# A wide convolution's operand copied from SBUF to SBUF in sixteen pieces, instead of through a tensor in memory

## The chip, the cores and the metric

The kernel runs on all 8 cores of one Trainium2 chip, one launch, the same program on every core; each core has one prompt sequence and 16 decode samples. The metric is device time in microseconds of the slowest core, taken as a median over runs. The cores exchange nothing.

## What is computed

One step of a decoder trunk with two layers, on x (8, 2048, 1024) and 128 single-token samples, in float32 at the outside. What matters here is the second layer:

```python
def odd_layer(h, buf, w_in, b_in, w_dw, b_dw, ln_g, ln_b, w_out, b_out):
    a, a_gate, z = jnp.split(h @ w_in + b_in, 3, axis=-1)
    u = a * jax.nn.sigmoid(a_gate)
    y, new_buf = causal_dwconv(u, buf, w_dw)          # depthwise, width 31, 1024 channels
    y = jax.nn.silu(layernorm(y + b_dw, ln_g, ln_b)) * jax.nn.silu(z)
    return y @ w_out + b_out, new_buf
```

The first layer is a gated linear attention with a short convolution beside it; both layers are preceded by an RMSNorm and added to the residual, and a last RMSNorm ends the trunk. The states of the attention and the last rows of each convolution's input are outputs too.

## The kernel before

The kernel is written by hand per engine: one function for each engine and phase, each a fixed list of instructions, ordered between engines by semaphores alone. `is_full(key)` waits until TensorE has filled a PSUM tile, `is_read(key)` until it has been read out. Phase A (`sp_A`, `pool_A`, `pe_P1`, `pe_P2`, ...) is the first layer, until about 733 us; phase C (`sp_C`, `pool_C`, `pe_C`, `act_C`, `dve_C`) is the second layer.

The wide convolution runs in 8 blocks c of 128 channels:

- `pe_cproj(c, b)` (L871) projects block c in 5 pieces of 416 (the last 400) token columns, 16 matmuls each: "ca" and the gate "cg".
- ScalarE takes the sigmoid of "cg" into `sg` (L1201), and `dve_u(c, b)` (L1530) writes u in bf16 into `uc[c % 2]`, 128 channels x 4 phases x 512: token 4n + r is at [channel, r, n]. For the last piece it also writes the 30 rows that are an output, and the samples' 16.
- The convolution wants another layout, X[c % 2]: partition 32 r + q, group g, column n, for channel 32 g + q. So 4 phases of 32 channels lie on the 128 partitions, and a width of 31 becomes 9 matmuls of 128 x 128 by 512 columns a group, with weights `Wcv` that POOL builds (L576). `pe_conv(g)` (L884) does one of 32 groups, 4 to a block; `pe_stat` (L895) sums the group's mean and square for the LayerNorm.
- Between the two, SyncE moves the block: one DMA (L452) writes `uc` to the internal tensor `ud` in memory, SyncE waits for it to land, and four DMAs (L457), one for each phase r, read it back into X, 32 partitions x 4 groups x 512 elements each.
- ScalarE adds the bias and writes the result to `ystage` (L1211), VectorE casts it for the statistics (`dve_yst`, L1537), and SyncE stores `ystage` to `yd` in memory with four DMAs a block (L461).

TensorE's order in `pe_C` is: projection of block c (5 pieces), then the convolution of block c - 1 (4 groups). After the last projection, four groups of the z projection (`pe_z`, L907) stand in its place ahead of block 7's convolution. After block 0's convolution VectorE also does the samples' taps (`dve_taps_s`, L1551 and L1554).

SyncE's order in `sp_C` is: loads of `wtap`, `row` and `scct` (the samples' convolution state, 1.9 MB), a wait for the attention state's store, `fgbc`, and `ccs` (a copy of 1.8 MB from memory to memory, L448). Then, for each c: wait until "ca" of the block's last piece has been read, the five transfers above, and the four stores of block c - 1. Before it overwrites X[c % 2], SyncE waits until the convolution of block c - 2 is full. In the same stretch POOL's own queue loads `w_z` and `w_oc`. All these transfers are of kind q1 (SyncE's) or q0 (POOL's) in the profile.

Of the kernel before, what the change touches and what calls it, by code (L numbers as in the profile page):

```python
# [8 lines left out]
BF16 = mybir.dt.bfloat16  # L9
# [46 lines left out]
def build_nc():  # L56
    nc = bass.Bass("TRN2", target_bir_lowering=False)
    pe, dve, act, pool, sp = nc.tensor, nc.vector, nc.scalar, nc.gpsimd, nc.sync
# [4 lines left out]
    for name, shape, dt in OUT_SPECS:  # L63
        D[name] = nc.dram_tensor(name, shape, dt, kind="ExternalOutput").ap()
    x1d = nc.dram_tensor("x1d", [TOK + NS, 1024], F32, kind="Internal").ap()
    ud = nc.dram_tensor("ud", [8, 128, 4, 512], BF16, kind="Internal").ap()
    yd = nc.dram_tensor("yd", [128, 8, 4, 512], F32, kind="Internal").ap()

    sems = {}
# [1 line left out]
    def S(name):  # L71
        if name not in sems:
            sems[name] = es.enter_context(nc.semaphore(name))
        return sems[name]

    def sb(name, shape, dt, stack=None):
        return (stack or es).enter_context(nc.sbuf_tensor("sb_" + name, list(shape), dt))
# [124 lines left out]
    X = [sb("X%d" % i, [128, 4, 520], BF16, esC1) for i in range(2)]  # L202
    uc = [sb("uc%d" % i, [128, 4, 512], BF16, esC1) for i in range(2)]
# [156 lines left out]
    def bk(key):  # L360
        return banks[U.of[key][0]]
# [4 lines left out]
    def is_full(key):  # L366
        b, n = U.of[key]
        return full[b], n

    def is_read(key):  # L370
        b, n = U.of[key]
        return read[b], n

    def is_free(key):

        b, n = U.of[key]
        return read[b], n - 1

    def fills(key):
        return full[U.of[key][0]], 1  # L380

    def reads_out(key):
        return read[U.of[key][0]], 1
# [52 lines left out]
    def rows(base, b, p):  # L436

        return base[512 * b:512 * (b + 1), :].rearrange("(i p) d -> p i d", p=4)[p]

    def sp_C():  # L440
        for n in range(2):
            sp.wait_ge(*is_read(("out%d" % n, 15)))
        sp.dma_start(out=wtap[:], in_=D["wtap"]).then_inc(S("wtap_in"), 16)
        sp.dma_start(out=row[:], in_=D["c_row"]).then_inc(S("row_in"), 16)
        sp.dma_start(out=scct[:], in_=D["scct"]).then_inc(S("scct_in"), 16)
        sp.wait_ge(S("out_glap"), 16)
        sp.dma_start(out=fgbc, in_=D["fgbc"]).then_inc(S("fg_in"), 16)
        sp.dma_start(out=D["ccs"][:, 0:29, :], in_=D["scc"][:, 1:30, :]).then_inc(S("out_ccs"), 16)  # L448
        for c in range(9):
            if c < 8:  # L450
                sp.wait_ge(*is_read(("ca", c, 4)))
                sp.dma_start(out=ud[c], in_=uc[c % 2][:]).then_inc(S("u_out%d" % (c % 2)), 16)  # L452
                sp.wait_ge(S("u_out%d" % (c % 2)), 16 * (c // 2 + 1))
                if c >= 2:
                    sp.wait_ge(*is_full(("cy", 4 * c - 5)))
                for r in range(4):
                    sp.dma_start(out=X[c % 2][32 * r:32 * r + 32, :, 8:520], in_=ud[c].rearrange("(g q) r n -> q r g n", g=4)[:, r]).then_inc(S("x_cv%d" % (c % 2)), 16)  # L457
            if c > 0:
                sp.wait_ge(*is_read(("cy", 4 * c - 1)))
                for p in range(4):  # L460
                    sp.dma_start(out=yd.rearrange("(g q) c p n -> q g c p n", g=4)[:, :, c - 1, p, :],  # L461
                                 in_=ystage[(c - 1) % 2][32 * p:32 * p + 32, :, :]).then_inc(S("y_out%d" % ((c - 1) % 2)), 16)
        sp.wait_ge(*is_full(("cg", 7, 4)))
        for i in range(2):
            sp.wait_ge(S("x1_row%d" % i), 256)
        sp.wait_ge(S("xs_row"), 32)
        for q in range(8):
            sp.dma_start(out=xo[q], in_=rows(x1d, q // 4, q % 4)).then_inc(S("xo_row%d" % q), 16)
        for i in range(2):
            sp.wait_ge(S("y_out%d" % i), 64 * 4)  # L470
        sp.wait_ge(S("dve_yss2"), 2)
        sp_y(0)
        sp.wait_ge(*is_read("st0"))
        sp_y(1)
        sp_y(2)
        sp.dma_start(out=xos[:], in_=x1d[TOK:TOK + NS, :]).then_inc(S("xos_in"), 16)
        sp_y(3)
        sp_y(4)
        for i in range(4):
            sp.wait_ge(*is_read(("cT", i)))  # L480
        sp.dma_start(out=D["ccs"][:, 29, :], in_=usTc).then_inc(S("out_ccs"), 16)
        sp.dma_start(out=D["ccp"], in_=ccpb).then_inc(S("out_ccs"), 16)
        for L in range(5, 7):
            sp_y(L)
        for b in range(4):
            if b == 1:
                sp_y(7)
            for p in range(4):
                q = 4 * b + p
                sp.wait_ge(S("dve_fin"), q + 1)  # L490
                sp.dma_start(out=rows(D["y"], b, p), in_=xo[q % 8]).then_inc(S("xo_row%d" % (q % 8)), 16)
            if b == 0:
                sp.wait_ge(S("dve_fins"), 1)
                sp.dma_start(out=D["ys"], in_=xos[:]).then_inc(S("out_ys"), 16)
            if b < 2:
                for p in range(4):
                    q = 4 * b + p
                    sp.wait_ge(S("xo_row%d" % q), 32)
                    sp.dma_start(out=xo[q], in_=rows(x1d, b + 2, p)).then_inc(S("xo_row%d" % q), 16)
        sp.wait_ge(S("out_ccs"), 48)  # L500
        sp.wait_ge(S("out_ys"), 16)
        for q in range(8):
            sp.wait_ge(S("xo_row%d" % q), 64)

    def sp_y(L):

        b, h = divmod(L, 2)
        if L >= 3:
            sp.wait_ge(S("dve_dd"), 4 * (L - 3) + 4)
        sp.dma_start(out=ybl[L % 3][:].rearrange("k c (p n) -> k (c p) n", p=4),  # L510
                     in_=yd[:, 4 * h:4 * h + 4, :, 128 * b:128 * (b + 1)].rearrange("k c p n -> k (c p) n")).then_inc(S("yb_in%d" % (L % 3)), 16)
# [362 lines left out]
    def pe_conv(g):  # L874

        c = g // 4
        key = ("cy", g)
        pe.wait_ge(S("pool_wcv"), g + 1)
        if g % 4 == 0:
            pe.wait_ge(S("x_cv%d" % (c % 2)), 64 * (c // 2 + 1))  # L880
            pe.wait_ge(S("dve_pad"), 2)
        pe.wait_ge(*is_free(key))
        for m in range(9):
            mm = pe.matmul(bk(key)[:], Wcv[g % 8][:, m, :], X[c % 2][:, g % 4, 8 - m:520 - m], start=(m == 0), stop=(m == 8))  # L884
        mm.then_inc(*fills(key))
# [45 lines left out]
    def pe_C():  # L931
        for c in range(9):
            for b in range(5):
                if c == 0 and b in (0, 2):
                    pe_h1(14 + b // 2)
                if c < 8:
                    pe_cproj(c, b)
            if c == 8:
                for i in range(4):
                    pe_z(0, i)  # L940
            for g in range(4 * c - 4, 4 * c):
                if g >= 0:
                    pe_conv(g)
                if g > 0:
                    pe_stat(g - 1)
# [571 lines left out]
    def dve_u(c, b):  # L1517

        k = 5 * c + b
        np_ = 384 if b == 4 else 416  # L1520
        pa = bk(("ca", c, b))
        bias = sm["binc"][:, c:c + 1]
        dve.wait_ge(*is_full(("ca", c, b)))
        dve.wait_ge(*is_read(("cg", c, b)))
        if b == 0 and c >= 2:
            dve.wait_ge(S("u_out%d" % (c % 2)), 16 * (c // 2))
        if b == 4:
            dve.scalar_tensor_tensor(out=ufl[:, c, :], in0=pa[:, 354:384], scalar=bias, in1=sg[k % 2][:, 354:384], op0=ALU.add, op1=ALU.mult).then_inc(S("dve_ufl"), 1)
            dve.scalar_tensor_tensor(out=ufs[:, c, :], in0=pa[:, 384:400], scalar=bias, in1=sg[k % 2][:, 384:400], op0=ALU.add, op1=ALU.mult).then_inc(S("dve_ufs"), 1)
        dve.scalar_tensor_tensor(out=uc[c % 2][:, :, 104 * b:104 * b + np_ // 4], in0=pa[:, :np_].rearrange("k (n p) -> k p n", p=4), scalar=bias,  # L1530
                                 in1=sg[k % 2][:, :np_].rearrange("k (n p) -> k p n", p=4), op0=ALU.add, op1=ALU.mult).then_inc(*reads_out(("ca", c, b)))
# [133 lines left out]

    sp_A()
    sp_C()
    pool_A()
    pool_C()
# [111 lines left out]
```

## Time and profile before

| | |
|---|---|
| time, median of 3 runs | 1189.89 us (1167.07 to 1251.79) |
| the profiled execution's own time | 1167.07 us |
| its span on the slowest core (5) | 1166.0 us; the eight cores 1155.2 to 1166.0 |
| PE busy | 984.8 us, 84% |
| PE weight loads | 499.3 us, 43% |
| DVE, ACT, POOL busy | 47%, 41%, 15% |
| mean granted TensorE clock, core 5 | 0.941 |
| memory read, written | 106.81 MB, 40.63 MB |

The span runs from the first to the last instruction of a core; the time has 1.1 us more around it. Busy time says what an engine did, not what the end waits for: the chain that ended last and the list of waits say that. In the rows below, "PE ps L884 <- DMA sb_X<-ud" means that TensorE's matmuls of line 884 waited for the DMA that writes X from ud. "SPq" is SyncE's queue; the time beside one of its DMAs is that of the issue, not of the transfer. "x4" is four instructions merged into one row; where they are far apart the row's time has the gaps in it.

### The profile page before, as it was taken

The numbers are of one execution on the slowest core, as the hardware profiler recorded it, in microseconds if no ns is written. First come the engines' busy times: TensorE is split into PE (matmuls) and PEld (weight loads), VectorE is DVE, ScalarE is ACT, GpSimd is POOL, SyncE is SP. The second block draws the span as 40 slices with busy tenths as digits, with TensorE's granted clock in tenths as the row PEclk, the third lists the DMA queues.
The fourth block names the chain that finished last, engine by engine and source line by source line (L and its number), as shares of the span: only waits on it lengthen the run. The fifth ranks groups of instructions, "written<-read, shape, count | busy, mean of one in ns | idle before, by whom it ended". The sixth has DMA issues, their size and how long they took to land.

```text
span 1166.0 us, 17492 instructions; the slowest of 8 cores (1155.2 to 1166.0 us)
## 1 busy us (share of the span) xinstructions
PE 984.8 (84%) x5584; PEld 499.3 (43%) x5584; DVE 549.6 (47%) x972; ACT 477.0 (41%) x954; POOL 177.3 (15%) x168
## 2 busy tenths in 40 slices
PE   0378799999899999999999898916999999299876
PEld 0244455555444444545444444502444444044322
DVE  0355565555536555655443444315444431443665
ACT  2244422222346545665544465302233335234462
POOL 1000000000002221220000002142223410321440
PEclk9978899999989999999999999967999999699997
DMA  9431296650123343332111118983222335911345
GB/s 168 111 108 55 38 159 113 114 100 1 33 70 116 123 128 115 128 126 73 39 37 39 39 54 147 200 214 91 73 73 74 103 82 139 255 43 37 123 136 212
DMA packets 52085, 119.29 MB, mean 102 GB/s; under 512 B 6334, under 2 KB 27871, under 8 KB 49917
## 3 DMA queue, kind: packets, MB, share of 16 engines
q1 hardware_dynamic: 42125, 73.95, 21.1%
q0 software_dynamic: 9872, 44.23, 18.8%
q8 instruction: 48, 0.79, 0.3%
q14 instruction: 40, 0.33, 0.1%
HBM read 106.81 MB, written 40.63 MB: 126 GB/s over the span
## 4 chain that ended last, share of the span: by engine, by line
PE 66%; ACT 10%; DMA 7%; DVE 7%; issue 5%; SPq 3%; ACTq 0%; DVEq 0%; POOL 0%; POOLq 0%
PE ps L614 19%; PE ps L655 12%; PE ps L871 7%; PE ps L734 5%; PE ps L724 5%; PE ps L884 4%; PE ps L907 4%; PE ps L928 3%; DMA ud<-sb_uc 3%; SPq L410 2%; DMA sb_ybl<-yd 1%; DMA glap<-sb_rr 1%; DVE sb_yst L1537 1%; DMA sb_c_binc<-binc 1%; ACT sb_om L1066 1%
## 5 line engine op out<-in xcount | busy, mean ns | idle before, releaser
L614 PE MATMUL ps<-sb_hT,sb_Wsc 128*128 128x416 bf16 (+1 forms) x1280 | 231.9, 345 | 1.6 <-DVE sb_hT L1263 1.6
L655 PE MATMUL ps<-sb_rr,sb_hT 128*128 128x512 bf16 (+1 forms) x816 | 190.1, 388 | 0.0
L614 PEld LDWEIGHTS ps<-sb_hT,sb_Wsc 128*128 128x128 bf16 x1280 | 127.4, 100 | 104.6 <-issue 10.6
L871 PE MATMUL ps<-sb_hT,sb_rr 128*128 128x416 bf16 (+1 forms) x640 | 115.5, 342 | 6.8 <-DVE sb_uc L1530 6.8
L655 PEld LDWEIGHTS ps<-sb_rr,sb_hT 128*128 128x128 bf16 (+1 forms) x816 | 79.8, 99 | 93.9 <-issue 12.6
L884 PE MATMUL ps<-sb_X,sb_Wcv 128*128 128x512 bf16 x288 | 69.9, 390 | 28.7 <-DMA sb_X<-ud 28.7
L576 POOL TENSOR_TENSOR sb_Wcv<-sb_eye,sb_wtap 128x1152 bf16<-128x1152 f32 x32 | 67.8, 2124 | 135.0 <-PE ps L884 115.0
L871 PEld LDWEIGHTS ps<-sb_hT,sb_rr 128*128 128x128 bf16 x640 | 63.1, 99 | 58.2 <-issue 11.2
L907 PE MATMUL ps<-sb_hT,sb_rr 128*128 128x512 bf16 x256 | 61.1, 399 | 29.1 <-DVE sb_szs L1642 16.6
L1537 DVE CAST sb_yst<-sb_ystage 128x512 bf16<-128x512 f32 x32 | 41.8, 1306 | 73.9 <-ACT sb_ystage L1211 73.9
L599 PE MATMUL ps<-sb_identb,sb_xn 128*128 128x128 bf16 (+1 forms) x136 | 16.4, 296 | 64.2 <-DVE sb_xn L1258 38.9
L1101 ACT ACTIVATE sb_xn<-sb_xt 128x1024 bf16<-128x1024 f32 x16 | 16.9, 1057 | 128.2 <-PE ps L747 104.8
L588 POOL TENSOR_TENSOR sb_ycT<-sb_sl,sb_szc 128x512 bf16<-128x512 f32 x32 | 44.3, 1391 | 153.2 <-ACT sb_sl L1177 131.2
L1530 DVE SCALAR_TENSOR_TENSOR sb_uc<-ps,sb_c_binc,sb_sg 128x416 bf16<-128x416 f32 (+1 forms) x40 | 37.4, 940 | 58.3 <-ACT sb_sg L1201 58.3
L724 PE MATMUL ps<-sb_Wob,sb_yT 128*128 128x512 bf16 (+1 forms) x272 | 64.3, 379 | 0.0
L928 PE MATMUL ps<-sb_rr,sb_ycT 128*128 128x512 bf16 x256 | 63.4, 392 | 0.0
L1201 ACT ACTIVATE sb_sg<-ps,sb_c_binc 128x416 f32<-128x416 f32 (+1 forms) x40 | 24.2, 605 | 95.3 <-PE ps L871 95.2
L734 PE MATMUL ps<-sb_rr,sb_omTf 128*128 128x512 bf16 x256 | 57.9, 379 | 0.0
L884 PEld LDWEIGHTS ps<-sb_X,sb_Wcv 128*128 128x128 bf16 x288 | 28.7, 100 | 64.4 <-issue 32.8
L1005 ACT COPY sb_rr<-ps 128x416 f32<-128x416 f32 (+1 forms) x40 | 20.1, 503 | 84.6 <-PE ps L614 84.6
L1288 DVE SCALAR_TENSOR_TENSOR sb_tb<-sb_ub,sb_c_wsT,sb_tb 128x416 f32<-128x416 f32 (+1 forms) x40 | 25.8, 645 | 61.2 <-ACT sb_tb L1009 61.2
L1007 ACT ACTIVATE sb_szb<-ps 128x416 f32<-128x416 f32 (+1 forms) x40 | 20.6, 515 | 78.6 <-PE ps L614 78.5
(224 smaller groups left out, 1360.5 us busy)
## 6 DMA issues: line engine op xcount, KB each, us to landing
sb_xr<-x SPq DMA_DIRECT2D x16, 512.0 KB, 4.9
sb_Wsc<-w_sc POOLq DMA_DIRECT2D x8, 1024.0 KB, 11.7
sb_xt<-x SPq DMA_DIRECT2D x16, 512.0 KB, 3.8
sb_s0r<-sgla POOLq DMA_DIRECT2D x32, 256.0 KB, 3.3
glas<-sb_s0r POOLq DMA_DIRECT2D x32, 256.0 KB, 3.1
x1d<-sb_xt SPq DMA_DIRECT2D x16, 512.0 KB, 2.7
yd<-sb_ystage SPq DMA_DIRECT2D x32, 256.0 KB, 3.7
sb_rr<-x1d SPq DMA_DIRECT2D x16, 512.0 KB, 7.4
```

Source lines behind the costliest of these rows:

```text
L576: pool.tensor_tensor(out=Wcv[g % 8][:].rearrange("k m (p c) -> k (m p) c", p=4), in0=eye32[:].rearrange("k (o c) -> k o c", o=1).broadcast ...
L588: pool.tensor_tensor(out=ycT[b % 2][:, c, :], in0=sl[k % 2][:], in1=szc[c][:], op=ALU.mult).then_inc(S("pool_ycT"), 1)
L614: mm = pe.matmul(bk(key)[:, :n], Wsc[c % 3][:, kc, g, :], hT[:, kc, 416 * b:416 * b + n], start=(kc == 0), stop=(kc == 7))
L655: mm = pe.matmul(bk((nm, t))[:nt(t), :], hT[:, kc, col0(t):col0(t) + nt(t)], WG[nm][:, kc, :], start=(kc == 0), stop=(kc == 7))
L724: pe.matmul(bk(key)[:nt(t), :], yT[:, c, col0(t):col0(t) + nt(t)], Wob[:, c, n * 512:(n + 1) * 512], start=(c == 0), stop=False)
L734: mm = pe.matmul(bk(key)[:ntok, :], src[:, kc * ntok:(kc + 1) * ntok], Wot[:, kc, n * 512:(n + 1) * 512], start=False, stop=(kc == 7))
L871: mm = pe.matmul(bk(key)[:, :n], Wab[c][:, kc, g, :], hT[:, kc, 416 * b:416 * b + n], start=(kc == 0), stop=(kc == 7))
L884: mm = pe.matmul(bk(key)[:], Wcv[g % 8][:, m, :], X[c % 2][:, g % 4, 8 - m:520 - m], start=(m == 0), stop=(m == 8))
L907: mm = pe.matmul(bk(key)[:], Wz[:, c, kc, :], hT[:, kc, 512 * b:512 * (b + 1)], start=(kc == 0), stop=(kc == 7))
L928: mm = pe.matmul(bk(key)[:ntok, :], lhs[:, c, :], Woc[:, c, n * 512:(n + 1) * 512], start=False, stop=(c == 7))
L1530: dve.scalar_tensor_tensor(out=uc[c % 2][:, :, 104 * b:104 * b + np_ // 4], in0=pa[:, :np_].rearrange("k (n p) -> k p n", p=4), scalar=bia ...
L1537: dve.tensor_copy(out=yst[g % 2][:, 0, :], in_=ystage[(g // 4) % 2][:, g % 4, :]).then_inc(S("dve_yst"), 1)
```

## The change

The internal tensor `ud` is gone. For each block, SyncE issues sixteen DMAs from `uc` straight to X, one for each channel group g and phase r: 32 partitions x 512 elements, 32 KB, in rows of 1 KB. They have no wait of their own between them; the waits ahead of them (the block's last piece read, the convolution of block c - 2 full) stay. Each counts 16, so TensorE waits for 256 a block on `x_cv` where it waited for 64. VectorE, before it overwrites `uc[c % 2]` in block c, waits for the sixteen transfers of block c - 2 (`x_cv`) where it waited for the store to `ud` (`u_out`).

```diff
--- before.py
+++ after.py
@@ -63,7 +63,6 @@
     for name, shape, dt in OUT_SPECS:
         D[name] = nc.dram_tensor(name, shape, dt, kind="ExternalOutput").ap()
     x1d = nc.dram_tensor("x1d", [TOK + NS, 1024], F32, kind="Internal").ap()
-    ud = nc.dram_tensor("ud", [8, 128, 4, 512], BF16, kind="Internal").ap()
     yd = nc.dram_tensor("yd", [128, 8, 4, 512], F32, kind="Internal").ap()
 
     sems = {}
@@ -449,12 +448,11 @@
         for c in range(9):
             if c < 8:
                 sp.wait_ge(*is_read(("ca", c, 4)))
-                sp.dma_start(out=ud[c], in_=uc[c % 2][:]).then_inc(S("u_out%d" % (c % 2)), 16)
-                sp.wait_ge(S("u_out%d" % (c % 2)), 16 * (c // 2 + 1))
                 if c >= 2:
                     sp.wait_ge(*is_full(("cy", 4 * c - 5)))
-                for r in range(4):
-                    sp.dma_start(out=X[c % 2][32 * r:32 * r + 32, :, 8:520], in_=ud[c].rearrange("(g q) r n -> q r g n", g=4)[:, r]).then_inc(S("x_cv%d" % (c % 2)), 16)
+                for g in range(4):
+                    for r in range(4):
+                        sp.dma_start(out=X[c % 2][32 * r:32 * r + 32, g, 8:520], in_=uc[c % 2][32 * g:32 * g + 32, r, :]).then_inc(S("x_cv%d" % (c % 2)), 16)
             if c > 0:
                 sp.wait_ge(*is_read(("cy", 4 * c - 1)))
                 for p in range(4):
@@ -877,7 +875,7 @@
         key = ("cy", g)
         pe.wait_ge(S("pool_wcv"), g + 1)
         if g % 4 == 0:
-            pe.wait_ge(S("x_cv%d" % (c % 2)), 64 * (c // 2 + 1))
+            pe.wait_ge(S("x_cv%d" % (c % 2)), 256 * (c // 2 + 1))
             pe.wait_ge(S("dve_pad"), 2)
         pe.wait_ge(*is_free(key))
         for m in range(9):
@@ -1523,7 +1521,7 @@
         dve.wait_ge(*is_full(("ca", c, b)))
         dve.wait_ge(*is_read(("cg", c, b)))
         if b == 0 and c >= 2:
-            dve.wait_ge(S("u_out%d" % (c % 2)), 16 * (c // 2))
+            dve.wait_ge(S("x_cv%d" % (c % 2)), 256 * (c // 2))
         if b == 4:
             dve.scalar_tensor_tensor(out=ufl[:, c, :], in0=pa[:, 354:384], scalar=bias, in1=sg[k % 2][:, 354:384], op0=ALU.add, op1=ALU.mult).then_inc(S("dve_ufl"), 1)
             dve.scalar_tensor_tensor(out=ufs[:, c, :], in0=pa[:, 384:400], scalar=bias, in1=sg[k % 2][:, 384:400], op0=ALU.add, op1=ALU.mult).then_inc(S("dve_ufs"), 1)
```

## Rows read from the trace of the kernel before

A line of "..." stands where lines are left out. Times are microseconds from the start of the span on core 5, the slowest of the profiled execution.

**Rows 1.** The page's fourth part: the chain that ended last, shares by line.

```profile
PE ps L614 19%; PE ps L655 12%; PE ps L871 7%; PE ps L734 5%; PE ps L724 5%; PE ps L884 4%; PE ps L907 4%; PE ps L928 3%; DMA ud<-sb_uc 3%; SPq L410 2%; DMA sb_ybl<-yd 1%; DMA glap<-sb_rr 1%; DVE sb_yst L1537 1%; DMA sb_c_binc<-binc 1%; ACT sb_om L1066 1%
```

**Rows 2.** That chain in order of time, 730 to 830 us: start, us, what.

```profile
751.97 34.70 DMA ud<-sb_uc
...
788.06 3.00 DMA sb_X<-ud
...
791.40 6.68 PE ps L884 x18
...
814.72 0.94 DVE sb_uc L1530
...
826.67 1.96 PE ps L884 x9
```

**Rows 3.** TensorE's waits from 700 to 980 us: total us, times, longest.

```profile
PE ps L884 <- DMA sb_X<-ud: 28.7, 1, 28.7
PE ps L871 <- DVE sb_uc L1530: 6.8, 2, 6.0
```

**Rows 4.** DMA issues of the whole run: count, KB each, median us to landing.

```profile
ud<-sb_uc SPq DMA_DIRECT2D x8, 512.0 KB, 2.6
...
sb_scct<-scct SPq DMA_DIRECT2D x1, 1920.0 KB, 38.8
ccs<-scc SPq DMA_DIRECT2D x1, 1856.0 KB, 34.3
```

**Rows 5.** Timeline from 715 to 830 us: start, us, engine and instructions.

```profile
736.90 0.53 SPq L445 DMA_DIRECT2D sb_scct<-scct  x1
...
740.21 22.45 PE L871 MATMUL ps<-sb_hT,sb_rr 128*128 128x416 bf16 x128 [0.78 <-DVE sb_uc L1530]
...
751.18 0.68 SPq L448 DMA_DIRECT2D ccs<-scc  x1
```

**Rows 6.** Windows: busy us of PE, PEld, DVE, ACT, POOL; clock; DMA share; GB/s.

```profile
784.00:786.00 2.00, 0.00 (x0) 0.00 (x0) 0.00 (x0) 0.00 (x0) 0.00 (x0) 0.50 0.32 129
...
792.00:796.00 4.00, 4.00 (x10) 1.36 (x9) 0.00 (x0) 0.50 (x1) 0.45 (x1) 0.50 0.56 131
796.00:800.00 4.00, 3.87 (x17) 1.57 (x16) 2.70 (x2) 2.03 (x4) 3.44 (x2) 0.90 0.00 0
```

**Rows 7.** DMA queues from 831.5 to 836.6 us: packets, MB, share of 16 engines.

```profile
DMA packets 576, 0.52 MB, mean 103 GB/s; under 512 B 64, under 2 KB 576, under 8 KB 576
...
q1 hardware_dynamic: 576, 0.52, 36.8%
```

**Rows 8.** Tile X: its DMA issues (ns min/median/max) and their landing.

```profile
L457 SPq DMA_DIRECT2D sb_X<-ud x32: 302/424/431, 786.7 to 956.3; - x32
...
DMA to landing us min/median/max: 2.4/2.9/3.2
```

**Rows 9.** SyncE's timeline from 786 to 985 us.

```profile
828.79 0.34 SPq L452 DMA_DIRECT2D ud<-sb_uc  x1
831.55 1.72 SPq L457 DMA_DIRECT2D sb_X<-ud  x4
837.82 2.88 SPq L461 DMA_DIRECT2D yd<-sb_ystage  x4
...
952.26 0.34 SPq L452 DMA_DIRECT2D ud<-sb_uc  x1
...
960.52 19.62 SPq L461 DMA_DIRECT2D yd<-sb_ystage  x8
```

**Rows 10.** The chain in order of time, whole run: convolutions of blocks 2, 7.

```profile
851.37 1.96 PE ps L884 x9
...
966.42 1.95 PE ps L884 x9
```

**Rows 11.** SyncE's timeline from 0 to 40 us.

```profile
7.55 2.88 SPq L410 DMA_DIRECT2D sb_c_bdwg<-bdwg  x1
10.46 6.80 SPq L410 DMA_DIRECT2D sb_c_lng<-lng  x1
```

## The prediction

> **What bounds the kernel now.** I read the chain that ended last first, by its lines. TensorE's matmuls head it, and of the two transfers that the change touches one stands in it, `ud<-sb_uc` with 3% [rows 1]. The chain in order of time shows that this 3% is a single place. The store of the first channel block to `ud` is issued at 751.97 us and takes 34.70 us to land. The four loads of X follow at once; the last is down at 788.06 + 3.00 = 791.06 us, and TensorE starts the convolution at 791.40 us [rows 2]. The list of waits gives it as one wait of 28.7 us, and has no other of L884 on X [rows 3]. The other seven blocks also make the trip through memory, but nobody waits for it.
>
> Why does the first one take 34.70 us, when the median of the eight is 2.6 us [rows 4]? The queue's own order tells it: `scct` at 736.90, `ccs` at 751.18, then the store [rows 5]. Both have nearly 2 MB, and they land 38.8 and 34.3 us after their issue, `ccs` at 751.18 + 34.3 = 785.5 us [rows 4, 5]; the store follows it by 1.2 us, at 751.97 + 34.70 = 786.67 [rows 2]. So the store doesn't take 34.7 us of work: it stands in line behind `ccs`, and lands when the line is empty. Between 784 and 786 us the 16 engines are busy only 32% [rows 6]: a few finish `ccs` late, the others are already idle. The line's last engine is what counts.
>
> **What the change removes.** In block 0, the landing of the store, the wait for it, and the four loads issued only after it, with 3.00 us from the last issue until it is down [rows 2]. TensorE starts 791.40 − 786.67 = 4.7 us after the store lands; that is all that the step through memory costs on the path. The line ahead, up to 785.5 us, stays, since the new transfers go to the same queue, after the same `ccs`.
>
> **What it adds in block 0.** The sixteen transfers are issued from 751.97 us on, behind `ccs`. They move the same 512 rows of 1 KB that the four loads move. For block 2, where nothing else runs, the four loads are 576 packets, 36 to an engine, at 36.8% of 16 engines over the 5.1 us from 831.5 to 836.6 [rows 7]: 0.368 × 5.1 × 16 / 576 = 52 ns each. Of the 36, 4 are the small ones that count the semaphore. Sixteen transfers give 32 + 16 = 48 an engine, 48 × 52 ns = 2.5 us. On the engine that finishes `ccs` last this comes after 785.5 us: the last piece is down at 788.0 us, and with the 0.34 us from landing to start [rows 2] TensorE begins at 788.3 us instead of 791.4. **Gain: 3.1 us.** Bounds: if the rows flow as fast as the store's did (1.2 us behind `ccs`), 786.7 + 0.3 = 787.0, a gain of 4.4 us. No row shows a copy from SBUF to SBUF. It could be dearer than the loads; if the queue takes nothing in advance, all sixteen are issued after 785.5 (rival 1), a loss of 4.5 us. I take 3.1 because the nearest row, the loads, has the same destination, row size and count.
>
> Would sixteen small ones overlap? The rows say that four transfers of 128 KB issued 0.43 us apart land 2.4 to 3.2 us after their issue each, so that they overlap [rows 8]. The Trainium skill (DMA: Bandwidth & Descriptors, "Rules for kernel authors") says that transfers under 64 KB pay mostly overhead and should be joined. With the fixed cost of about 2.0 us a DMA that the same page gives for GpSimd's path, sixteen that don't overlap would make 32 us a block, an estimate from that page. The overlap in the rows speaks against that sum for this queue; what it would do here is rival 2.
>
> **What follows the start.** From 791.40 us the chain is TensorE with the scalar and vector work on its results: VectorE's sample taps come right behind the fourth cast and put off its next product to 814.72 us, for which TensorE waits 6.0 us [rows 2, 3]. The taps follow block 0's casts, so they and the wait move left by the same 3.1 us; `scct`, which they need, was down at 736.90 + 38.8 = 775.7 us [rows 4, 5]. TensorE's clock is at its lower level, 1.2 GHz (granted 0.50), before the start and until 796 us, and 0.90 in the next 4 us [rows 6]. It had been idle since 740.21 + 22.45 = 762.7 us [rows 5]; and the level is the lower one at 784 to 786 us already, ahead of the new start. So the slow first matmuls move left too, at no gain or loss.
>
> **Blocks 1 to 7: what the sixteen issues cost.** Before, SP issues one store (0.34 us), waits, and issues four loads (1.72 us) per block; after, sixteen transfers. The loads' issues have 302 ns at the least and 431 ns at the most, median 424 [rows 8]; sixteen cost between 16 × 0.30 = 4.8 and 16 × 0.43 = 6.9 us. I take 6.9, the value near the median. Block 2: issued from 828.79 us, all down by 828.8 + 6.9 + 3.2 = 838.9 us, where the loads before were down by 831.55 + 1.72 + 2.9 = 836.2 [rows 8, 9]; the convolution that needs them starts at 851.37 us [rows 10]. So they are hidden under the next block's projection, with 12.5 us to spare; without that cover the block would lose 2.7 us. The tightest is block 7, where only three groups of the convolution and four of the z projection lie between: 952.26 + 6.9 + 3.2 = 962.4 us against a start at 966.42 us, 4.0 us to spare [rows 9, 10]. What stands behind these issues on SP are the four `yd` stores: block 1's begin at 837.82 us, after 828.79 + 6.9 = 835.7, and block 6's at 960.52, after 959.2 [rows 9]. They are not put off; if the issues were dearer they would be, and ScalarE needs that buffer again only two blocks later. Nothing on POOL's queue moves. Block 1's transfers go behind block 0's in the same line, and their convolution starts at 826.67 us [rows 2].
>
> VectorE's wait for the buffer `uc` is now for the transfers to X, two blocks back, instead of for the store. Behind it on VectorE are the gated products and the casts of the statistics. The first such wait comes ahead of the product at 814.72 us [rows 2], 26 us after X of block 0 is down by the sum above. Later ones have a whole block between. Cost: nothing.
>
> The 4 MB written to memory and read back are gone, but the memory is not what this stretch waits for after 786 us; I put no gain on it.
>
> **Sum.** 3.1 us off a span of 1166.0, and the profiled execution took 1167.07 us, 1.1 more: 1162.9 + 1.1 = **1164.0 us**. This execution is the lowest of three, whose median is 1189.89 us, 22.8 more: the same kernel moves by far more than this change should. Two per cent, 23 us, is about what a measurement of this kernel can tell from no change, and all of the gain is a seventh of that.
>
> **Rival 1: the queue takes only so many.** At the start of the kernel SP issues ten transfers in some 6 us, and then `bdwg` and `lng` take 2.88 and 6.80 us to issue while the earlier ones are in flight [rows 11]. So about eleven may be outstanding. At 752 us, `row`, `scct`, `fgbc` and `ccs` are, and up to seven of the sixteen get in; as `row`, `scct` and `fgbc` land, three more; the last six are issued behind 785.5 us: 785.5 + 6 × 0.43 + 3.0 = 791.1 us, where it is today. Gain nil. If none gets in, 785.5 + 16 × 0.43 + 3.2 = 795.6 us, with 0.3 to the start a loss of 4.5 us. **Time 1167**, up to 1171.6. For it: the rows of the start. Against: those ten had 8 pieces and more an engine, the new ones have two.
>
> **Rival 2: each small transfer waits for the one before (slower).** If a transfer from SBUF to SBUF were finished before the next begins, a block would take 16 × 2.4 = 38.4 us at the shortest landing [rows 8], plus 2.9 us for the `yd` stores: 41.3 us against the 24.7 us from one block's first issue to the next, (952.26 − 828.79) / 5 [rows 9]. Six blocks × 16.6 = 100 us, **about 1267 us**. It begins to cost in block 7 at 14.2 / 16 = 0.89 us a transfer and in every block at (24.7 − 2.9) / 16 = 1.36 us; over 2% (3.9 us a block) it needs 1.6 us. Against it: the loads' spacing and landings.
>
> **Rival 3: the transfers don't stand behind `ccs` (faster).** If 16 transfers in pieces of 32 rows found idle engines and were down before TensorE asked, at 762.7 us, the whole 28.7 us would be gone: **1138 us**. It needs a line that lets later work pass on every engine; the store that landed 1.2 us after `ccs`, 34.7 us after its issue, says no.
>
> **Chances.** Forecast 0.76, rival 1 0.15, rival 2 0.04, rival 3 0.03, something else of either sign 0.02. The first two are both within 2%: same 0.91; slower 0.05; faster 0.04. The range: best bound 1167.07 − 4.4 = 1162.7, worst 1171.6; three more us below for the spread of like executions gives 1159. Above, the median of the three runs shown lies at 1189.89, and a median of the changed kernel may lie there as well, so the range ends at 1190.
>
> **What would show it.** In the changed profile: one wait of L884 on X, 25 to 26 us instead of 28.7, with the start near 788.3 us, some 3 us behind the landing of `ccs`; no other wait of L884 for a DMA; sixteen issues of 0.3 to 0.43 us, except in block 0, where long ones would mean rival 1; a gap of 24.7 us between blocks as now; and 4 MB fewer written to memory, 4 MB fewer read. The prediction is wrong if the landings grow beyond 14 us in the steady blocks, or if the wait in block 0 ends before `ccs`.

## The result and the profile after

The changed kernel takes 0.9955 of the time of the kernel before, 95% interval 0.9939 to 0.9971: some 5.3 us less (3.4 to 7.1). In a second series, beside the experiments, it was 0.9967 (0.9955 to 0.9980), 3.9 us (2.3 to 5.2). The medians over all runs are 1186.77 us (12 runs, 1161.71 to 1240.17) and 1189.89 us (13 runs). They lie 2% above the profiled executions because in more than half of the runs one die, or both, had a lower granted clock, and the ratios leave such runs out. The profiled execution of the changed kernel took 1163.81 us (before: 1167.07), on the slowest core 1162.8. It read 102.62 MB and wrote 36.44 MB, 4.2 MB less each way than before.

The chain by line, the page's fourth part, answers to [rows 1]: in the place of `ud<-sb_uc` with 3% stands `sb_X<-sb_uc` with 2%.

```profile
PE ps L612 19%; PE ps L653 12%; PE ps L869 8%; PE ps L732 5%; PE ps L722 5%; PE ps L882 4%; PE ps L905 4%; PE ps L926 3%; DMA sb_X<-sb_uc 2%; SPq L409 2%; DVE sb_yst L1535 2%; DMA sb_ybl<-yd 1%; DMA sb_c_binc<-binc 1%; ACT sb_om L1064 1%; DVE sb_rr L1602 1%
```

The chain in order of time on the slowest core, 0, from 725 to 835 us (start, us, what), answers to [rows 2]:

```profile
752.41 0.60 SPq L455
...
761.99 27.00 DMA sb_X<-sb_uc
788.99 0.35 issue
789.34 6.83 PE ps L882 x18
...
812.78 0.94 DVE sb_uc L1528
...
824.80 1.96 PE ps L882 x9
```

On this core all sixteen issues stand one behind another, none held up, and then comes one long landing: 761.99 + 27.00 = 788.99 us. This is core 0, though, and the rows of before are of core 5. The waits of core 5 after, from 700 to 1000 us, compare like with like [rows 3]:

```profile
PE ps L882 <- DMA sb_X<-sb_uc: 25.6, 1, 25.6
PE ps L869 <- DVE sb_uc L1528: 6.7, 2, 5.9
```

25.6 us, where the prediction had 28.7 − 3.1 = 25.6. On that core `ccs` is issued at 752.44 us and lands 33.6 us later, at 786.04; the last of the sixteen is down at 762.51 + 26.58 = 789.09, 3.05 us behind it, and TensorE starts at 789.44:

```profile
752.44 0.64 SPq L447 DMA_DIRECT2D ccs<-scc  x1
```

```profile
ccs<-scc SPq DMA_DIRECT2D x1, 1856.0 KB, 33.6
```

```profile
762.51 26.58 DMA sb_X<-sb_uc
...
789.44 5.70 PE ps L882 x14
```

The three fences are SyncE's timeline, the DMA issues with their landing, and the chain.

The pace of the issues is not the same everywhere. On cores 0, 3, 5 and 6 all sixteen go out at some 0.6 us each. On cores 1, 4 and 7 SP is held up from the tenth, the ninth and the eighth on, for three or four issues of 1.1 to 2.6 us, and on core 2 the third takes 1.57 us. The chain of core 7, 745 to 800 us, has the eighth to the eleventh, and the sixteenth with its landing:

```profile
757.78 1.94 SPq L455
...
759.75 2.23 SPq L455
...
762.02 2.34 SPq L455
...
764.41 1.26 SPq L455
...
768.42 15.56 DMA sb_X<-sb_uc
```

Even there the last one is issued at 768.42 us, long before `ccs` lands at 752.60 + 28.4 = 781.0 us. On all eight cores TensorE starts 3.0 to 3.5 us behind the landing of `ccs`, so the hold-up cost nothing.

Tile X on the slowest core (issues in ns, landing in us) answers to [rows 8], and SyncE's timeline from 715 to 1010 us to [rows 9]:

```profile
L455 SPq DMA_DIRECT2D sb_X<-sb_uc x128: 507/591/5686, 752.4 to 960.1; - x128
...
DMA to landing us min/median/max: 1.8/1.9/32.6
```

```profile
827.30 10.41 SPq L455 DMA_DIRECT2D sb_X<-sb_uc  x16
837.81 3.07 SPq L459 DMA_DIRECT2D yd<-sb_ystage  x4
851.68 10.56 SPq L455 DMA_DIRECT2D sb_X<-sb_uc  x16
...
950.45 10.24 SPq L455 DMA_DIRECT2D sb_X<-sb_uc  x16
960.78 17.41 SPq L459 DMA_DIRECT2D yd<-sb_ystage  x8
```

An issue takes 0.59 us in the median, not 0.42, and sixteen take 10.0 to 10.8 us a block from block 2 on. The landing is shorter than for the loads, 1.9 us against 2.9 (32 KB against 128 KB each). The `yd` stores wait right behind the sixteen: block 1's begin at 837.81, when the last issue is over at 827.30 + 10.41 = 837.71.

### The profile page after: what moved, and what is told of

It is laid out like the page before. It is cut to its first block, busy times and chain, and to the rows that moved or that the text cites. A ratio compares the mean times of both kernels' runs of the same rounds, so it can differ in the third digit from the quotient of the medians.

```text
span 1162.8 us, 17572 instructions; the slowest of 8 cores (1150.0 to 1162.8 us)
## 1 busy us (share of the span) xinstructions
PE 985.7 (85%) x5584; PEld 499.5 (43%) x5584; DVE 549.6 (47%) x972; ACT 477.0 (41%) x954; POOL 177.5 (15%) x168
## 3 DMA queue, kind: packets, MB, share of 16 engines
HBM read 102.62 MB, written 36.44 MB: 120 GB/s over the span
## 4 chain that ended last, share of the span: by engine, by line
PE 67%; ACT 10%; DVE 8%; issue 6%; DMA 5%; SPq 3%; ACTq 0%; DVEq 0%; POOL 0%; POOLq 0%
PE ps L612 19%; PE ps L653 12%; PE ps L869 8%; PE ps L732 5%; PE ps L722 5%; PE ps L882 4%; PE ps L905 4%; PE ps L926 3%; DMA sb_X<-sb_uc 2%; SPq L409 2%; DVE sb_yst L1535 2%; DMA sb_ybl<-yd 1%; DMA sb_c_binc<-binc 1%; ACT sb_om L1064 1%; DVE sb_rr L1602 1%
## 5 line engine op out<-in xcount | busy, mean ns | idle before, releaser
L882 PE MATMUL ps<-sb_X,sb_Wcv 128*128 128x512 bf16 x288 | 70.1, 391 | 25.1 <-DMA sb_X<-sb_uc 25.1
L905 PE MATMUL ps<-sb_hT,sb_rr 128*128 128x512 bf16 x256 | 61.5, 400 | 28.4 <-DVE sb_szs L1640 15.9
L882 PEld LDWEIGHTS ps<-sb_X,sb_Wcv 128*128 128x128 bf16 x288 | 28.7, 100 | 60.8 <-issue 29.2
```

The source lines that it names most:

```text
L905: mm = pe.matmul(bk(key)[:], Wz[:, c, kc, :], hT[:, kc, 512 * b:512 * (b + 1)], start=(kc == 0), stop=(kc == 7))
```

## Experiments

Where only one execution can be compared with the kernel before, its time is given and called that of one execution. Kernels said to be on one chip were run side by side with the kernel before.

**Which block carries the gain.** Two kernels do a part of the change each, block 0 or the other seven. A third puts the written half of the traffic back: block 0's convolution doesn't wait for it, only VectorE does two blocks later, before it overwrites the buffer, as in the kernel before. The 4 MB are not read back.

```diff
+DIRECT = (0,)                    # b0_direct;  (1, ..., 7) in b17_direct
+                if c not in DIRECT:
                     sp.dma_start(out=ud[c], in_=uc[c % 2][:]).then_inc(...)
...
+                        if c in DIRECT:
                             sp.dma_start(out=X[c % 2][32 * r:32 * r + 32, g, 8:520], in_=uc[...])
```

b0_direct. 

> Only block 0 is copied from SBUF to SBUF; blocks 1 to 7 make the trip through memory as before. Theory 1 (the whole gain is the two round trips saved at the end of the line behind ccs): the same as the whole change, ratio about 0.9955, 3 to 5 us below before, TensorE's wait on X some 25 us on the slowest core instead of 28.7. Rival (part of the gain comes from the memory traffic that the other blocks no longer make): clearly less than the whole change, 1 to 3 us.

b17_direct. 

> Block 0 makes the trip through memory as before; only blocks 1 to 7 are copied from SBUF to SBUF. Theory 1: no gain, within 1 us of before, the wait on X at 26 to 29 us as before, all other landings hidden. Rival (memory traffic): 2 us or more faster. Second rival (the dearer issues on SP cost something): 1 us or more slower.

after_again. 

> The changed kernel unaltered, on the same chip as the three beside it, as their yardstick: ratio 0.9955 within 0.002.

```diff
 # store_behind: the change, and behind the sixteen transfers of each block
+                sp.dma_start(out=ud[c], in_=uc[c % 2][:]).then_inc(S("u_out%d" % (c % 2)), 16)
```

store_behind. 

> The change, with each block's store to memory put back behind its sixteen transfers; nobody on the path waits for it and the tensor is not read. 4 MB are written to memory again. Theory 1: as the change, ratio 0.9955 within 0.002, since nothing on the path has moved. Rival (memory traffic): half of the gain lost or more.

Measured, the first four on one chip. The last column is the time from the landing of `ccs` (its issue and its time to landing) to the first matmul of the convolution:

| kernel | ratio to before | 95% interval | wait on X, mean of 8 cores | `ccs` landed to start, mean of 8 cores |
|---|---|---|---|---|
| b0_direct | 0.9973 | 0.9964 to 0.9983 | 21.7 us | 3.3 us |
| b17_direct | 1.0001 | 0.9990 to 1.0011 | 26.3 us | 6.4 us |
| store_behind | 0.9976 | 0.9966 to 0.9986 | 22.0 us | 3.6 us |
| after_again | 0.9967 | 0.9955 to 0.9980 | 22.0 us | 3.4 us |
| before (first profile) | 1 | | 26.8 us | 6.6 us |
| after (first profile) | 0.9955 | 0.9939 to 0.9971 | 22.9 us | 3.3 us |

The last column parts the kernels cleanly: every core with the copy in block 0 starts 3.0 to 4.4 us behind `ccs`, every core with the trip through memory 5.8 to 8.4 us. So the change is worth 3 us at this place, whenever `ccs` lands.

Block 0 alone gives 3.1 us (2.0 to 4.2), blocks 1 to 7 together nothing (within 1.3 us). TensorE's waits in the two kernels, on their slowest cores, 700 to 1000 us:

```profile
PE ps L902 <- DMA sb_X<-sb_uc: 25.8, 1, 25.8
```

```profile
PE ps L902 <- DMA sb_X<-ud: 30.1, 1, 30.1
```

In the second, 112 transfers from SBUF to SBUF stand with four loads from `ud`, and the one wait is for those four. The dearer issues cost nothing that shows either, since b17_direct is not slower (a cost and a gain from less traffic could still cancel within its 1.3 us). The memory traffic isn't needed to explain the gain: b0_direct still reads 106.29 MB and writes 40.11 MB, and with 4 MB of stores put back (40.63 MB written, as before) the kernel keeps 2.8 us. Whether the traffic is worth the last microsecond, the overlapping intervals of store_behind, after_again and b0_direct don't tell. b0_direct's 3.1 us lies at the low end of what was expected, after_again's 0.9967 within it; store_behind misses its bound (0.9955 within 0.002) by a hair, and has lost a quarter of after_again's gain, not half.

**What stands ahead of X.** Four kernels change the order on SyncE's queue only (and, in the last two, the place of VectorE's sample taps).

```diff
 # ccs_late_direct (on the change), ccs_late_memory (on the kernel before)
-        sp.wait_ge(S("out_glap"), 16)
-        sp.dma_start(out=fgbc, in_=D["fgbc"]).then_inc(S("fg_in"), 16)
-        sp.dma_start(out=D["ccs"][:, 0:29, :], in_=D["scc"][:, 1:30, :]).then_inc(S("out_ccs"), 16)
         for c in range(9):
...                                   # behind block 1's transfers
+            if c == 1:
+                sp.wait_ge(S("out_glap"), 16)
+                sp.dma_start(out=fgbc, ...)
+                sp.dma_start(out=D["ccs"][:, 0:29, :], ...)
 # loads_late_direct: scct goes there too, and VectorE's taps to block 3
-            if c == 1:
+            if c == 3:
                 dve_taps_s()
 # taps_spread: instead of the one call, two of eight channel blocks in each of blocks 2 to 5
+            if 2 <= c < 6:
+                dve_taps_c(c)
```

ccs_late_direct. 

> The change, with the loads of fgbc and the copy ccs issued by SP behind block 1's transfers instead of ahead of block 0's. The line ahead of X is then only scct, which landed 775.7 us in the profile before. Theory 1 (the path through this place is the line, and block 0's copy ends some 3 us behind what stands ahead of it): TensorE starts near 779 us, the wait on X 13 to 17 us, ratio near 0.988. Rival (the DMA engines are full with POOL's load of w_oc whatever SP's order is): the wait stays above 22 us and the ratio above 0.994.

ccs_late_memory. 

> The kernel before, trip through memory kept, with fgbc and ccs behind block 1's transfers. Theory 1: the order gives nearly all that it gives to the changed kernel; the trip through memory costs 3 to 4 us at this one place still, so 3 to 4 us slower than the same order with the direct copy, ratio near 0.991. Rival (with a short line the direct copy is worth much more, because the store had to wait its turn and the loads again): 8 us or more between the two.

loads_late_direct. 

> As the first, with scct too behind block 1's transfers, and VectorE's sample taps moved from block 1 to block 3, since scct lands later. Only wtap and row stand ahead of X. Theory 1: X of block 0 is down at 764 to 768 us, the wait is 5 us or less, 20 to 25 us faster than before, ratio near 0.98. Rival (POOL's w_oc holds the engines): a wait of 10 us or more is left.

taps_spread. 

> As the one before, with the sample taps done two channel blocks at a time in blocks 2 to 5, 2.2 us each, instead of 9 us in one piece. Theory 1: the 6.0 us wait of TensorE for VectorE's product goes with the long piece, 4 to 6 us faster than the kernel before in this list, ratio near 0.975. Rival: VectorE is late at several places instead, and the gain is under 2 us.

ccs_late_2. 

> The kernel ccs_late_direct again, unaltered, for a time of its own, since its runs so far were too few. The waits on X were 12.6 to 16.5 us. Expected: 12 to 14 us faster than before, ratio 0.988 to 0.990; rival, 8 us or less, if part of the time saved in that wait is given back later.

Of three of them there is one execution each to set beside one of the kernel before (1166.06 us): ccs_late_memory 1155.58 us, loads_late_direct 1147.32, taps_spread 1138.08. Of ccs_late_direct there is none, so it was run again beside other runs of the kernel before. That run, ccs_late_2, gave 1155.02 us, median of four, ratio 0.9912 (0.9897 to 0.9926), 10.3 us faster than before.

The waits on X fall to 11.5 to 15.7 us in ccs_late_2 (on core 4 the wait of 15.0 us stands as one for `Wcv`), to 14.1 to 17.9 us with the trip through memory kept. The chain of ccs_late_2 on its slowest core, 745 to 850 us:

```profile
760.72 17.25 DMA sb_X<-sb_uc
778.32 6.66 PE ps L883 x18
```

`scct` is down at 736.89 + 38.2 = 775.1 us on that core, X at 777.97, 2.9 us behind it: the copy again ends some 3 us behind what stands ahead of it. TensorE starts 3.1 to 3.9 us behind `scct` on the eight cores here, and 6.1 to 6.9 us behind it in ccs_late_memory: the same 3 us between copy and trip as behind `ccs`. The line sets the place, as theory 1 had it. The line is also full: from 736 to 787 us the 16 DMA engines of core 0 are busy all the time in the changed kernel (share 1.02, 223 GB/s), with POOL's load of `w_oc` among the rest. The expected 12 to 14 us became 10.3, though. In the profiles 11.0 us are saved at the start of the convolution (778.32 against 789.34) and 8.6 at the end (1154.2 against 1162.8). Of the difference 1.9 us stand in TensorE's wait for `szs`, a product of VectorE at the start of the last phase, 17.8 us here and 15.9 in the changed kernel; before it was 16.6, so it varies by about that much anyway. Moving `ccs` needs no other change: it takes the kernel before to 1155.58 us, where the direct copy has it at 1162 to 1164. Between the two with `ccs` late there is half a microsecond in the time, from one execution on one side and other runs on the other; the 3 to 4 us expected show at the start of the convolution but not in the time, and nor do the 8 us of the rival.

With `scct` late too, the wait is 7.0 to 9.8 us on the six cores where it shows as one for X (5.9 and 7.0 us for `Wcv` on the others), where 5 us or less were expected, and the execution is 18.7 us shorter than before, a little under the 20 to 25 expected. With the taps spread, the long product wait is 0.8 us, the wait before the convolution 5.7 to 6.9 us and the execution 28.0 us shorter, 9.2 us more than loads_late_direct where 4 to 6 were expected. The times are from one execution each.

**What the sixteen could have cost.** Two kernels make the transfers dearer.

```diff
 # serial: behind each of the sixteen transfers
+                        sp.wait_ge(S("x_cv%d" % (c % 2)), 256 * (c // 2) + 64 * g + 16 * r + 16)
 # halves: each transfer in two of 256 columns (TensorE and VectorE wait for 512 a block)
+                        for h in range(2):
+                            sp.dma_start(out=X[c % 2][32 * r:32 * r + 32, g, 8 + 256 * h:264 + 256 * h], in_=uc[c % 2][32 * g:32 * g + 32, r, 256 * h:256 * h + 256])
```

serial. 

> The change, with SP waiting for each of the sixteen transfers to land before it issues the next. It puts rival 2 of the prediction there. With the measured landing of 1.9 us after an issue and some 0.1 us to the next, sixteen take 32 us and the four stores 3 us: 35 us a block against the 24.7 us that TensorE needs. Six blocks x 10 us: some 60 us slower, near 1220 us (TensorE waits on X in every block from 2 on). Rival (a block has more slack than the sum says): under 20 us slower.

halves. 

> The change with each transfer cut in two halves of 16 KB: thirty-two issues a block. At 0.6 us an issue they take 19.5 us and land by 21.5 us after the block's last product. Blocks 1 to 6 have 22.2 us, so nothing there; block 7 has 14.1 us and starts some 7 us late; block 0 ends later by the extra pieces, 1 to 3 us. Theory 1: 7 to 10 us slower than the change, ratio to before about 1.003 to 1.006. Rival (issues don't count, bytes do): as the change, 0.996.

Serial took 1258.92 us in one execution; the other, 1336.35 us, isn't used. TensorE's waits and SyncE's timeline from 820 to 920 us:

```profile
PE ps L883 <- DMA sb_X<-sb_uc: 111.1, 7, 50.8
```

```profile
848.00 28.59 SPq L455 DMA_DIRECT2D sb_X<-sb_uc  x16
...
881.10 32.12 SPq L455 DMA_DIRECT2D sb_X<-sb_uc  x16
```

Seven waits, 111.1 us together; the longest, 50.8, is block 0's, since here the sixteen begin one at a time only when `ccs` is down. That block was missing in the expected 60 us; the other six sum to 60.3. Of the 93 us over the kernel before (1166.26), 82 are longer waits on X (111.1 against 28.7 us); the rest isn't accounted for (the mean granted clock on that core is 0.915 against 0.941). So rival 2 of the prediction (1267 us) is about what this kernel would be if the transfers didn't overlap, and the changed kernel shows that they do.

Halves: 1.0131 (1.0094 to 1.0169), 15 us slower than before, where 0.3 to 0.6% were expected. Its four executions lie apart, 1176.23, 1177.75, 1182.40 and 1186.25 us; the first two are 11 us above the median before (1166.26), so it is slower than expected either way. Only the profiled one, of 1176.23 us, is accounted for here. SyncE's timeline (745 to 1000 us) and the chain (740 to 800 us, and the whole run) on the slowest core:

```profile
951.43 20.67 SPq L456 DMA_DIRECT2D sb_X<-sb_uc  x32
```

```profile
760.42 0.57 SPq L456
761.04 2.52 SPq L456
...
763.60 1.96 SPq L456
...
765.61 3.17 SPq L456
...
774.95 6.34 SPq L456
```

```profile
790.58 6.66 PE ps L883 x18
...
971.53 1.80 DMA sb_X<-sb_uc
973.68 3.63 PE ps L883 x9
```

Two places. In block 7 the last piece is issued at 971.53 and TensorE starts at 973.68 instead of some 965.6, 8.1 us late (36.9 us of waits in all, 28.8 in the longest): that is as expected, issues do count. In block 0 of this core the first sixteen issues take some 0.6 us each, and the seventeenth, at 761.04, takes 2.52; the next ones up to 6.34. SP is held up until 781.3 us, and the last nine go out from then to 786.9, around the landing of `ccs` at 784.5; the convolution starts at 790.58 us, and the wait is 28.8 us. Over the eight cores the start lies 5.3 to 6.9 us behind `ccs`, 2.7 us more in the mean than with sixteen. This is rival 1 of the prediction, with issues held up until `ccs` is nearly down; with sixteen they are not. 8.1 + 3.7 us (28.8 against the 25.1 of core 0) are 11.8 of the 12.4 us between this span, 1175.2, and that of the changed kernel, 1162.8.

**The best of them.** POOL's load of `w_oc` goes behind its first eight weight tiles, on top of taps_spread.

```diff
-        pool.dma_start(out=Woc, in_=D["w_oc"]).then_inc(S("woc_in"), 16)
+            if g == 8:
+                pool.dma_start(out=Woc, in_=D["w_oc"]).then_inc(S("woc_in"), 16)
```

woc_late. 

> The kernel taps_spread, with POOL's load of w_oc (2 MB, needed only near 1030 us) issued after POOL's first eight weight tiles of the convolution instead of at 734 us. Theory 1 (what is left of the wait, 6 us, is the share of the DMA engines that w_oc takes from wtap, row and X): the wait goes to 2 us or less, near 1133 us, ratio near 0.972. Rival (POOL's own eight tiles, 2.1 us each, are what the convolution waits for next): the wait stays at 4 us or more, but is one for sb_Wcv.

1136.39 us, median of five, ratio 0.9753 (0.9736 to 0.9770): 28.8 us faster than before. TensorE goes from the projection to the convolution with 0.2 us between; the chain on the slowest core, 745 to 800 us, and the timeline from 770 to 783 us:

```profile
744.88 19.30 PE ps L871 x111
764.19 0.21 issue
764.40 2.12 PE ps L884 x9
...
781.88 16.26 PE ps L871 x80
```

```profile
771.94 8.37 POOL L576 TENSOR_TENSOR sb_Wcv<-sb_eye,sb_wtap 128x1152 bf16<-128x1152 f32 x4
...
773.14 7.80 DVE L1537 CAST sb_yst<-sb_ystage 128x512 bf16<-128x512 f32 x2 [1.48 <-ACT sb_ystage L1211]
...
780.86 1.01 PE L895 MATMUL ps<-sb_yst,sb_phase 128*128 128x512 bf16 x2 [6.30 <-DVE sb_yst L1537]
```

The wait on X is 1.0 us at most on any core. So what was left of the wait, 5.7 to 6.9 us in taps_spread, was due to `w_oc` on POOL's queue. TensorE now waits 6.3 us for VectorE's casts instead. One of them, issued at 773.14 us, takes 7.46 us; the one right behind it, with no tile beside it, takes 0.41 us. The one at 850.45 us, beside a single one of POOL's weight tiles, takes 1.54 us, and the median of all is 1.60. Here POOL builds four tiles in a row (8.37 us, until 780.31), and the cast ends at 780.60, when they are done. So neither the expectation nor its rival has it quite: the wait for X or `Wcv` is gone, and most of it comes back one step on (6.3 us on seven cores, 3.5 on core 2). Over taps_spread's one execution of 1138.08 the median gains 1.7 us.

## Why the prediction was right or wrong

**What bounds, and where.** Right: one wait, in block 0, for a transfer that stands in line behind `ccs`. Moving `ccs` moves it; the change in blocks 1 to 7 does not.

**The number.** The 1164.0 us was wrong as a forecast of the time that is reported. The step that failed is the anchor in the sum: 3.1 us taken off the lowest of three executions, 1167.07, while the time before is the median, 1189.89. Against that median 1164.0 reads as 2.2% faster, 25.9 us; the median moved by 3.1 us, to 1186.77. (That it moved by just the forecast gain is chance: the executions of the changed kernel alone lie 78 us apart.) The text said that the median was 22.8 us higher, widened the range to 1190 for it, and then let the point stand at the low end; the number should have been 1189.9 − 3.1 = 1186.8, or the gain should have been given as a ratio, 0.9973.

**The size of the gain.** 3.1 us against 5.3 (3.4 to 7.1) in the first series, and 3.9 (2.3 to 5.2) in the second: too small by the first, within the second. On the core it was worked out for it was exact, 28.7 to 25.6 us, but by two errors that cancel: the sixteen ended 3.05 us behind `ccs`, not 2.5, and `ccs` took 33.6 us there, not 34.3. What one core shows isn't the whole. Measured from the landing of `ccs`, core 5 gained 2.5 us (5.9 to 3.4) and the mean of eight cores 3.2 us (6.56 to 3.34): that is the 3.1 us of the sum, on the cores together. The mean wait fell by 3.9 us in those two profiles, from 26.8 to 22.9, since the landing of `ccs` and the end of the projection also lie elsewhere from execution to execution (`ccs` is down between 775.1 and 785.9 us before, 777.0 and 786.0 after), and the time is the slowest core's. Whether the first series' extra 2 us are scatter of that or lighter memory traffic isn't settled; b0_direct at 3.1 us needs no second source.

**Overlap.** Right, and the Trainium skill's rule (DMA: Bandwidth & Descriptors, "Rules for kernel authors": under 64 KB mostly overhead) can be read here against two kernels. The row of tile X shows transfers of 32 KB issued 0.6 us apart and landing 1.9 us after their issue, in the median; made to wait for each other, they cost the 93 us of serial. The overhead is there, but hidden, so the 32 us a block (the prediction's estimate from that page of the Trainium skill) describe serial, 28.6 and 32.1 us for the issues of its blocks at 848 and 881 us, and not the changed kernel.

**Issues on SP.** Mis-sized: 6.9 us a block forecast, 10.0 to 10.8 measured, 0.59 us each, since the cost was taken from loads out of memory. With the shorter landing, block 7 is down at 960.1 + 1.9 = 962.0 us against a start at 964.55, 2.5 us to spare instead of 4.0. The `yd` stores were put off by some 2 us in block 1, which the prediction denied unless issues were dearer, and nobody waited for them. b17_direct puts all of that at nothing, within 1.3 us; halves shows that it was near the edge.

**Rival 1.** Its hold-up happened on half of the cores, its cost on none. The long issues in block 0 that the prediction named as its sign stand on cores 1, 4 and 7, after nine, eight and seven transfers (it had said seven), and one on core 2. What it had wrong is the wait for a place: its last six issues were to go out only behind `ccs`, and here SP goes on at full pace from 765.5 to 765.8 us, when `wtap`, still in flight on those three cores, lands too (764.1 to 765.9; on the four cores that took all sixteen it was down by 756.0). That `wtap` is the cause wasn't tested. The count of eleven isn't a fixed one either: with `row`, `scct`, `fgbc` and `ccs` ahead, core 0 took all sixteen and one more, and block 1's second (1.41 us at 766.91) was held up, where nobody waited. In halves the hold-up lasted until 781.3 us on the slowest core, and there it cost.

**Taps, clock, VectorE's wait.** As forecast: the longest wait for the product after the taps is 5.9 us on core 5 (6.0 before), the granted clock there is 0.50 until 794 us and 1.00 from 796 on (before, 0.50 until 796 and 1.00 from 798), and no wait of VectorE on the transfers shows.

## What to carry to other kernels

Before shortening a transfer that somebody waits for, see how much of its time is its own: this one had 34.7 us to landing, of which 1.2 us lay behind the transfer ahead of it in the same queue. Reordering that queue was worth two to three times as much as removing the trip through memory (10.5 us, from one execution, against 3.1 to 5.3), and on the kernel before it needed no other change. Look at all cores before naming what happened in a queue: the slowest showed no issue held up, and three others did. State a small gain as a ratio, or against the statistic that will be compared.

## What was not expected of the hardware

- An issue on SP of a copy from SBUF to SBUF of 32 rows of 1 KB took 0.59 us (0.51 at the least), and of 32 rows of 512 B 0.58 us; a load of 128 rows of 1 KB from memory took 0.42. So between these it doesn't go with the bytes.
- Such a copy of 32 KB lands 1.9 us after its issue (median) where nothing is ahead of it in the queue, the loads of 128 KB from memory 2.9 us.
- With four larger transfers in flight, SP's queue took sixteen of these at full pace on core 0 (rows of 1 KB) and on core 1 of halves (rows of 512 B), and the ones held up after them took 1.4 to 6.3 us to issue. With a fifth in flight (`wtap`, 0.6 MB) it took nine, eight and seven on cores 1, 4 and 7, and the next three or four took 1.1 to 2.6 us. It had stopped taking more at about eleven at the start of the kernel, so it isn't the number of transfers alone.
- VectorE's cast of 128 x 512 from float32 to bf16 in SBUF took 0.41 us alone, 1.54 us beside one POOL tile of 2.1 us, and 7.46 us beside four in a row (woc_late).
- The same copy of 1.8 MB from memory to memory (`ccs`) landed 17.7 to 35.2 us after its issue on the eight cores of the first profile (18.4 to 34.3 in the second). The short ones are those issued last (17.7 us from 757.4 us, 19.2 from 762.3; 18.4 from 758.6), so the moments of landing lie closer together, within 11 us.
